# A log-count mask with ScalarE sums, packed sample rows, and the state decay on ScalarE

### What does this kernel compute?

```python
x = x + 0.5 * swiglu(rmsnorm(x, g_ffn1), w_ffn1_in, w_ffn1_out)
qa, ka, va, qg, kg, vg, rg, log_a = project(rmsnorm(x, g_mix), w_in, ...)

# attention, 16 heads x 64: the (window, dilation) patterns (128,1), (512,4), (2048,16), each a
# softmax of its own, combined with weights in proportion to their softmax denominators
o_att = combine_by_denominator(outs, lses)

# gated linear attention, 4 heads, key 128, value 256; for a sample token
S = exp(gt)[..., None] * S + kt[..., :, None] * vt[..., None, :]
o = einsum("bhk,bhkv->bhv", qt, S)

x = x + merge(o_att, o_gla, rg, ...)           # norms, gate, @ w_out
x = x + 0.5 * swiglu(rmsnorm(x, g_ffn2), w_ffn2_in, w_ffn2_out)
y = rmsnorm(x, g_final)
# outputs: y of prompt and sample, keys and values of both, the states of both
```

### What does the change do?

The counts enter the mask once as logarithms: the additive mask becomes log(count) divided by the score scale, and so the exponential already holds the count. ScalarE sums the exponentials as it writes them (`accum_out`), and VectorE's multiply-and-sum in `norm` goes. The multiplication of the sample states by their decay moves from GpSimd to ScalarE, to a fixed place in the plan (`decay`, one slot ahead of `rec`). Sample rows are packed: 8 tokens x 16 feature tiles are one 128 x 128 transpose at the start and at the end, and the two halves of a projection's sample rows are one transpose of 64 rows (after `stage` has put them side by side), with one store in place of two.

```diff
@@ -155,21 +156,24 @@
...
     for b in range(TS):
+        put(s + 2 * b - 1, "decay", b)
         put(s + 2 * b, "rec", b)
...
+    put(by_buf["va", 0] - 2, "log_counts", 0)
     for grp in range(2):
...
         put(s + 3, "nat", ("ka", 1, grp))
-        put(s + 4, "nat", ("va", 2, grp))
-        put(s + 5, "nat", ("ka", 2, grp))
-        put(by_buf["qa", 4 * grp] + 2, "nat", ("qa", 2, grp))
+        if grp:
+            put(s + 4, "nat", ("va", 2, grp))
+            put(s + 5, "nat", ("ka", 2, grp))
+            put(by_buf["qa", 4] + 2, "nat", ("qa", 2, grp))
         for i in range(H_ATT // 2):
@@ -637,16 +644,17 @@
...
                     pe.wait_ge(gains_new, 1)
+                    pe.wait_ge(xs_new, 1)
                 pe.wait_ge(x_in[q], 16)
-                if q == 0:
-                    pe.wait_ge(xs_in, 16)
                 for n in range(4):
...
                     for half in range(2):
-                        pe.transpose(g[:, n, half * P:(half + 1) * P], xn[:, half, f], ident[:, :])
-                    mm = pe.transpose(g[:, n, TP:T], xns[0:TS, f], ident[0:TS, 0:TS])
+                        mm = pe.transpose(g[:, n, half * P:(half + 1) * P], xn[:, half, f], ident[:, :])
                 mm.then_inc(x_turned, 1)
+                if q == 0:
+                    pe.wait_ge(xs_in, 16)
+                    pe.transpose(g1[:, 2, 0:P], xns[:, :], ident[:, :]).then_inc(xs_turned, 1)
@@ -673,9 +681,13 @@
...
                 pe.wait_ge(proj_new, TILES_BEFORE["in", m] + CN_T)
-                cols, n = (slice(half * P, (half + 1) * P), P) if half < 2 else (slice(TP, T), TS)
+                if half == 2:
+                    i = S_ROWS.index((name, grp))
+                    pe.wait_ge(staged, i + 1)
+                    pe.transpose(out[0:AT_T * TS, 0:P], rows_s[:, i % 2, P:P + AT_T * TS], ident[:, :]).then_inc(done, 1)
+                    return
                 for t in range(4):
-                    mm = pe.transpose(out[0:n, t * P:(t + 1) * P], proj[name][:, 4 * grp + t, cols],
+                    mm = pe.transpose(out[:, t * P:(t + 1) * P], proj[name][:, 4 * grp + t, half * P:(half + 1) * P],
                                       ident[:, :])
@@ -949,11 +961,13 @@
             def turn_out(q):
...
                 g = groups[q % 2]
-                for half in range(3):
-                    rows_n, cols = (P, slice(half * P, (half + 1) * P)) if half < 2 else (TS, slice(TP, T))
+                for half in range(2):
                     for n in range(4):
-                        mm = pe.transpose(g[0:rows_n, half, n * P:(n + 1) * P], x[:, 4 * q + n, cols],
+                        mm = pe.transpose(g[:, half, n * P:(n + 1) * P], x[:, 4 * q + n, half * P:(half + 1) * P],
                                           ident[:, :])
+                if q == FO_BLOCKS - 1:
+                    pe.wait_ge(xst_new, FO_BLOCKS)
+                    mm = pe.transpose(g[:, 2, 0:P], xst[:, :, :].rearrange("p k b -> p (k b)"), ident[:, :])
                 mm.then_inc(fin_turned, 1)
@@ -969,11 +983,13 @@
...
             for half in range(3):
-                n, cols = (P, slice(half * P, (half + 1) * P)) if half < 2 else (TS, slice(TP, T))
-                pe.matmul(g0[0:n, 3, half:half + 1], ssq[:, 0, cols], ones[:, 1, :], start=True, stop=False,
-                          skip_group_check=True)
-                mm = pe.matmul(g0[0:n, 3, half:half + 1], ssq[:, 1, cols], ones[:, 1, :], start=False,
-                               stop=True, skip_group_check=True)
+                if half == 2:
+                    pe.wait_ge(sst_new, 1)
+                for part in range(2 if half < 2 else 1):
+                    sums = ssq[:, part, half * P:(half + 1) * P] if half < 2 else (
+                        sst[:, :, :].rearrange("p k b -> p (k b)"))
+                    mm = pe.matmul(g0[:, 3, half:half + 1], sums, ones[:, 1, :], start=part == 0,
+                                   stop=part == 1 or half == 2, skip_group_check=True)
             mm.then_inc(fmean_full, 1)
@@ -1101,16 +1118,17 @@
...
                         act.wait_ge(rowss_out[r], 16 * (n_s[0] // 2))
-                    dst = rows_s[0:TS, r, :]
-                act.activation(dst, bank[0:TS if half == 2 else P, 0:512], ACT.Copy).then_inc(done, 1)
+                    dst = rows_s[0:AT_T * TS, r, 0:P]
+                src = bank[0:AT_T * TS, 0:P] if half == 2 else bank[:, 0:512]
+                act.activation(dst, src, ACT.Copy).then_inc(done, 1)
                 if name == "vg" and half < 2:
...
                 if half == 2:
-                    heads = slice(8 * grp, 8 * grp + 8)
-                    out = {"vg": lambda: rows_v[:, cols], "qa": lambda: rows_q[:, cols],
-                           "ka": lambda: nk_s[0, :, 0, heads, :].rearrange("b h d -> b (h d)"),
-                           "va": lambda: nv_s[0, :, 0, heads, :].rearrange("b h d -> b (h d)")}[name]()
+                    out = {"vg": lambda: rows_v.rearrange("b (f c) -> f b c", c=P),
+                           "qa": lambda: rows_q.rearrange("b (f c) -> f b c", c=P),
+                           "ka": lambda: nk_s[0, :, 0, :, :].rearrange("b (f e) d -> f b (e d)", e=2),
+                           "va": lambda: nv_s[0, :, 0, :, :].rearrange("b (f e) d -> f b (e d)", e=2)}[name]()
                     act.dma_start(out, dst).then_inc(rowss_out[r], 16)
@@ -1122,6 +1140,17 @@
...
                         act.dma_start(out, dst).then_inc(van_out, 16)
+
+            def stage(name):
+
+                i = [n for n, _ in S_ROWS].index(name)
+                if i >= 2:
+                    bank, k = USE["nat", (S_ROWS[i - 2][0], 2, 1), 0]
+                    act.wait_ge(full[bank], k + 1)
+                m = max(i for i, (_, b, t) in enumerate(BLOCKS) if (b, t) == (name, 4))
+                act.wait_ge(proj_new, TILES_BEFORE["in", m] + CN_T)
+                dst = rows_s[:, i % 2, P:P + AT_T * TS].rearrange("p (f b) -> p f b", b=TS)
+                act.activation(dst, proj[name][:, :, TP:T], ACT.Copy).then_inc(staged, 1)
@@ -1184,6 +1212,14 @@
...
                                ACT.Copy).then_inc(done, 1)
+
+            def decay(b):
+                act.wait_ge(a_exp, 1)
+                act.wait_ge(st_in[b % 4], 16 * (b // 4 + 1))
+                for h in range(H_GLA):
+                    st = stream[:, b % 4, h * DV:(h + 1) * DV]
+                    a = act.activation(st, st, ACT.Copy, scale=a_s[:, h, b:b + 1])
+                a.then_inc(decayed, 1)
@@ -1195,11 +1231,15 @@
             def exp(h):
...
                 one, two, t0 = sm[:, h % 2, 0:P], sm[:, h % 2, P:3 * P], 8 * (h % 2)
-                act.activation(one, one, ACT.Exp, scale=HD ** -0.5, bias=tiny[:, t0 + 2:t0 + 3])
-                act.activation(two, two, ACT.Exp, scale=HD ** -0.5, bias=tiny[:, t0 + 3:t0 + 4]).then_inc(e_new, 1)
+                act.activation(one, one, ACT.Exp, scale=HD ** -0.5, bias=tiny[:, t0 + 2:t0 + 3],
+                               accum_out=tiny[:, t0 + 4:t0 + 5])
+                act.activation(two, two, ACT.Exp, scale=HD ** -0.5, bias=tiny[:, t0 + 3:t0 + 4],
+                               accum_out=tiny[:, t0 + 5:t0 + 6]).then_inc(e_new, 1)
             def probs_t(h):
                 bank, done = filled(act, "probs_t", h)
+                if h == 0:
+                    act.wait_ge(masks_new, 1)
                 if h:
@@ -1614,11 +1656,17 @@
...
+            def log_counts():
+                dve.wait_ge(attc_in, 32)
+                for least, gain in ((2.0, math.log(2.0)), (3.0, math.log(1.5))):
+                    link(dve.tensor_scalar(pt[:, :], mult[:, :], least, gain * HD ** 0.5, ALU.is_ge, ALU.mult))
+                    link(dve.tensor_tensor(mask[:, :], mask[:, :], pt[:, :], ALU.add))
+                dve.sem_inc(masks_new, 1)
+
             def score(h):
...
                 if h == 0:
-                    dve.wait_ge(attc_in, 32)
                     taken(dve, "gate", 0, 2)
@@ -1636,10 +1684,6 @@
...
                 dve.wait_ge(e_new, h + 1)
-                dve.tensor_tensor_reduce(one, one, mult[:, 0:P], 1.0, 0.0, ALU.mult, ALU.add,
-                                         tiny[:, t0 + 4:t0 + 5])
-                link(dve.tensor_tensor_reduce(two, two, mult[:, P:3 * P], 1.0, 0.0, ALU.mult, ALU.add,
-                                              tiny[:, t0 + 5:t0 + 6]))
                 link(dve.reciprocal(tiny[:, t0 + 6:t0 + 8], tiny[:, t0 + 4:t0 + 6]))
@@ -1821,17 +1867,19 @@
...
                     a.then_inc(fin_g, 1)
+                    dve.wait_ge(fin_g, q + 1)
+                    dve.tensor_copy(xst[:, 4 * q:4 * q + 4, :], x[:, 4 * q:4 * q + 4, TP:T]).then_inc(xst_new, 1)
+            dve.wait_ge(ssq_new, 16)
+            dve.tensor_tensor(sst[:, :, :], ssq[:, 0:1, TP:T].to_broadcast([P, KT, TS]),
+                              ssq[:, 1:2, TP:T].to_broadcast([P, KT, TS]), ALU.add).then_inc(sst_new, 1)
             dve.wait_ge(froot, 1)
```

(78 more changed lines are left out.)

### Where does the old version spend its time?

The page is one execution under the profiler, slowest core; times in us unless marked ns, Lnnn a source line. Parts: engine busy times, 40 slices in busy tenths (PEclk is TensorE's granted clock), DMA queues, the critical chain, the costliest instruction groups (busy, mean ns, idle before and its releaser), DMA issues.

```text
span 2124.1 us, 40426 instructions
## 1 busy us (share of the span) xinstructions
PE 2072.7 (98%) x16663; PEld 2042.5 (96%) x16663; DVE 1178.6 (55%) x1288; ACT 881.6 (42%) x986; POOL 150.1 (7%) x93
## 2 busy tenths in 40 slices
PE   8999999999999999999999899999999999999997
PEld 7999999999999999999987799999999999999997
DVE  6555555555444445655588977655555555544443
ACT  5433434433344335433245635444443334434332
POOL 0000000000000001005342450000000000000000
PEclk9999999999999999999999899999999999999999
DMA  6655565565555565448876464656666655655553
GB/s 193 189 179 181 165 195 178 179 180 182 180 179 179 166 193 150 143 130 298 287 245 196 136 215 153 195 165 195 179 179 181 181 179 168 188 181 178 178 172 109
DMA packets 199865, 387.52 MB, mean 182 GB/s; under 512 B 14475, under 2 KB 22869, under 8 KB 199493
## 3 DMA queue, kind: packets, MB, share of 16 engines
q1 hardware_dynamic: 193312, 377.80, 57.8%
q10 hardware_dynamic: 5796, 6.53, 0.9%
q0 software_dynamic: 656, 1.74, 0.2%
HBM read 376.91 MB, written 9.11 MB: 182 GB/s over the span
## 4 chain that ended last, share of the span: by engine, by line
PE 88%; DVE 6%; ACT 2%; DMA 2%; issue 1%; POOL 0%; ACTq 0%; SPq 0%; DVEq 0%
PE g L575 28%; PE g L576 28%; PE g L577 28%; DVE wl L1379 2%; ACT wh L992 1%; DMA raw<-in_w_out_dram 1%; PE g L772 0%; DVE dif L1566 0%; DMA out_dram<-stream 0%; PE g L839 0%; DVE am L1589 0%; DMA bcast<-rows_q 0%; PE g L955 0%; PE g L678 0%; DVE sm L1639 0%
## 5 line engine op out<-in xcount | busy, mean ns | idle before, releaser
L1379 DVE TENSOR_TENSOR wl<-raw,wh 128x1024 fp32r<-128x1024 f32 x658 | 819.8, 1256 | 793.2 <-ACT wh L992 793.0
L992 ACT ACTIVATE wh<-raw 128x1024 fp32r<-128x1024 f32 x658 | 689.6, 1055 | 872.9 <-PE g L577 837.4
L575 PE MATMUL g<-xh,wh 128*128 128x264 f32 x3584 | 1030.5, 288 | 15.3 <-DVE va L1533 6.7
L576 PE MATMUL g<-xl,wh 128*128 128x264 f32 x3584 | 1023.3, 286 | 0.0
L577 PE MATMUL g<-xh,wl 128*128 128x264 f32 x3584 | 1022.8, 285 | 0.0
L575 PEld LDWEIGHTS g<-xh,wh 128*128 128x128 f32 x3584 | 680.4, 190 | 21.2 <-DVE wl L1379 16.6
L576 PEld LDWEIGHTS g<-xl,wh 128*128 128x128 f32 x3584 | 679.3, 190 | 0.3
L577 PEld LDWEIGHTS g<-xh,wl 128*128 128x128 f32 x3584 | 677.7, 189 | 0.0
L575 PE MATMUL g<-uh,wh 128*128 128x264 f32 x1408 | 400.9, 285 | 0.0
L576 PE MATMUL g<-ul,wh 128*128 128x264 f32 x1408 | 400.6, 284 | 0.0
L577 PE MATMUL g<-uh,wl 128*128 128x264 f32 x1408 | 400.5, 284 | 0.0
(11 more groups left out here) (235 smaller groups left out, 1160.3 us busy)
## 6 DMA issues: line engine op xcount, KB each, us to landing
raw<-in_w_ffn_in_dram SPq DMA_DIRECT2D x352, 512.0 KB, 4.5
raw<-in_w_ffn_out_dram SPq DMA_DIRECT2D x176, 512.0 KB, 3.7
raw<-in_w_in_dram SPq DMA_DIRECT2D x96, 512.0 KB, 4.0
raw<-in_w_out_dram SPq DMA_DIRECT2D x32, 512.0 KB, 5.0
stream<-in_state_gla_dram SPq DMA_DIRECT2D x8, 512.0 KB, 5.4
bcast<-rows_v SPq DMA_DIRECT2D x8, 512.0 KB, 6.6
out_dram<-stream ACTq DMA_DIRECT2D x8, 512.0 KB, 7.4
stream<-in_cache_att_k_dram SPq DMA_DIRECT2D x8, 512.0 KB, 5.9
```

The costliest lines, as they stand in the source:

```text
L575: pe.matmul(out(n), hi, a, start=first and k == 0, stop=False)
L576: pe.matmul(out(n), hi, b, start=False, stop=False)
L992: act.activation(dst, src, ACT.Copy).then_inc(hi_done, 1)
L1379: dve.tensor_tensor(dst, src, h.bitcast(F32), ALU.subtract).then_inc(lo_done, 1)
```

### How fast was the old version?

| | before |
|---|---|
| median of 3 runs | 2129.31 us (2127.81 to 2131.55) |
| the profiled execution's own time | 2126.48 us |
| its span in the profile | 2124.1 us |
| TensorE matmul busy | 2072.7 us (98%) |
| VectorE busy | 1178.6 us (55%) |
| ScalarE busy | 881.6 us (42%) |
| GpSimd busy | 150.1 us (7%) |
| mean DMA rate | 182 GB/s |

### What was predicted before the run?

TensorE sets the end outside the mixer, VectorE paces the attention stretch. Terms of 8 + 1.6 + 1.5 = about 11 us off 2129.3 gave 2118 us, range 2108 to 2127, chance of faster 0.82.

### What happened to the run time?

Run time went down by 0.76%.

The changed kernel takes 2112.06 us (median of 4 runs, 2110.22 to 2116.27) where the kernel before took 2129.55 us in the same comparison: a ratio of 0.9924 with a 95% interval of 0.9909 to 0.9939, so some 16 us less (17.5 us by the medians). Measured once more beside the experiments, the same kernel gave 0.9930 (0.9910 to 0.9949). Executions of one kernel differ by several microseconds here, and most of that arises in the mixer: two traces of the changed kernel, 4.1 us apart in span, are 3.7 us apart between one weight piece early in the mixer and one behind it; the profiled execution of the changed kernel was its slowest of the four (2116.27 us).

The account below looks back on a forecast made before the run.

Parts of the forecast that it names:

- VectorE's relief: Attention stretch, 1060 to 1215 us: VectorE paces the weight pieces; taking 15.2 us of multiply-and-sum off it gives about 8 us.
- The start: Start of the kernel: eight of the sixteen sample transposes lie on the chain, 0.20 us each, about 1.6 us.
- The last product and the tail: End of the kernel: fewer small transposes, sharing 1 to 2 us with the mixer; the tail a few tenths.
- The mixer's rows: Mixer: fewer small transposes may give part of the 1 to 2 us shared with the last product.
- The decay: Sample states in the mixer: 36.0 us leave GpSimd for ScalarE; no direct gain, since TensorE does not wait for them.
- The way to slower that was feared: Mixer: ScalarE waits for state loads (GpSimd waited 18.7 us); all passed to TensorE, 2137 us; chance of slower 0.07.

### Why was the prediction right, and which terms were mis-sized?

The forecast was 2118 us, 11 us less than before, as the sum of 8 us from VectorE's relief in the attention stretch, 1.6 us at the start, and 1 to 2 us from fewer small transposes and the tail. Measured were 2112.06 us, a ratio of 0.9924 (0.9909 to 0.9939). The main cause was named rightly: it is the multiply-and-sum taken off VectorE. With the whole change but those instructions put back, the kernel took 2124.12 us, against 2111.85 us for the whole in the same comparison: by the ratios 10.6 of the 14.9 us that the whole gave there. The forecast fell short mainly because this term and the start were put too low. As an estimate, 10.6 us for the relief, 1.9 for what is left of the start and 1.7 for the last product and the tail come to 14.2 us.

**VectorE's relief, put at 8 us.** The step was: in the stretch in which the attention heads run, VectorE paces TensorE, so work taken off VectorE shortens it. That held, and the term was somewhat too small for the whole. Between the same two weight pieces (blocks of 128 x 1024 weights) of that stretch TensorE idles for 24.0 us in the whole with the multiply-and-sums put back and for 13.8 us in the whole; each of these pauses of over 1 us ends with a VectorE instruction, and the stretch is 174.8 and 163.6 us long. Two traces alone would not show it, but ten do: the stretch lasts 163.6 to 166.8 us where VectorE is busy in it for 140.5 to 147.6 us, and 171.4 to 175.9 us where it is busy for 148.6 to 157.4 us. Alone on the kernel before the mask gave 6.8 us (ratio 0.9968, 0.9953 to 0.9983), and within the whole 10.6 us by the ratios (0.9930 and 0.9980).

Two things were not in the sum. The first is the clock: over the stretch the granted share was 0.91 with the multiply-and-sums and 0.95 without, and matmuls behind a pause run at the lower level. In that pair of traces it is the smaller part, since 10.1 of the 11.2 us are idle time and only 1.1 us busy time. The second is GpSimd. The two multiply-and-sums were costed at 15.2 us by the rows of one execution; in the other four traces that have them they took 19.5 to 26.0 us, because VectorE stands still while GpSimd works on the cached keys and values. What is taken out comes back in part in the two scalings behind them, which divide the exponentials by their sums: 11.9 to 18.0 us in the five traces with the multiply-and-sums, 19.5 to 29.8 us in the five without. With 23.9 us put back in the whole, these scalings took 17.7 us in place of 25.7, and VectorE was busy in the stretch for 153.44 us in place of 140.49, a difference of 13.0 us.

The trace shows which instructions wait: a scaling of two elements a partition took 1.54 us in place of 0.17 and ended within 0.03 us of GpSimd's product, while the step that adds the mask to scores read from PSUM kept a mean of 419 ns with and 418 without the multiply-and-sums, though some of these ran beside GpSimd too, and a reduction that lay wholly within a GpSimd product took 1.21 us like the others. The Trainium skill, "SBUF — State Buffer", section "Who interferes with whom", says that VectorE and GpSimd share one pair of ports: an instruction of VectorE with two inputs in SBUF contends with a GpSimd instruction that reads SBUF, `tensor_scalar` can take the pair too, and `tensor_reduce` on this chip never contends. By that rule a relief of VectorE beside a busy GpSimd is worth less than the time of the instructions taken out, and the trace agrees: 23.9 us out, 13.0 us less busy.

**The start, put at 1.6 us.** This term was too small. Only the 0.20 us that the chain showed for each of eight sample transposes were counted. What mattered was the whole group: two transposes and a small one took 0.82 us, two transposes alone take 0.48 us (1.94 us for eight). Over the eight groups on the chain that is 2.6 us, and the first product with weights starts at 17.99 us in place of 20.62. The first groups no longer wait for the sample rows, and VectorE's first weight piece starts at 13.60 us in place of 16.53, 2.9 us sooner; the last two groups of eight transposes now wait for the prompt rows instead (3.5 and 0.7 us). The lead is 2.97 us until the first half-step ends, and 1.9 us of it are left early in the mixer. With the packing of the two ends alone, the start and the end together, the kernel took 2122.74 us, 6.8 us less (4.3 to 9.4 by the interval), which is more than its trace accounts for.

**The last product and the tail, inside the 1 to 2 us.** This was sized rightly. Each of the three blocks that turn out rows is 0.43 us shorter, 1.3 us together. From the last update of `x` to the end it is 16.6 us before and 16.2 after, the few tenths that were forecast.

**The mixer's rows, counted with a small gain.** Fewer small transposes for the sample rows of the mixer's projections were to give part of the 1 to 2 us. That is not borne out in general: packing these rows alone made the kernel 4.5 us slower (ratio 1.0021, 1.0010 to 1.0032), and taking it out of the whole cost 4 us, with overlapping intervals. That less work on TensorE has nothing to give while VectorE ends its pauses is an argument and not shown; that it costs something alone is measured, but its cause is open, since one trace of a mixer that varies by microseconds from run to run does not single it out.

**The decay, put at nothing.** Right as far as the runs can tell: moved to ScalarE alone it gave a ratio of 1.0005 (0.9993 to 1.0017), and with it back on GpSimd the whole had 0.9931 (0.9914 to 0.9948) against 0.9930. The way to slower that was feared, ScalarE waiting for the state loads as GpSimd had, did not come: ScalarE's 32 scalings had 0.0 us of idle time before them. At its fixed place in the plan the state had always landed.

The single pair of traces, one of the kernel before and one of the changed kernel, would have taught the wrong thing if its stages had been believed. In it the attention stretch took 166.3 us before and 166.5 after, and the stall at the hand-over to the cached keys shrank from 4.4 to 2.8 us as if the decay had done it. Both were the draw of one execution each: in this pair the two scalings grew from 13.6 to 29.7 us, more than the 15.2 us taken out. Over the whole mixer even this pair shows 6.0 us of gain (424.1 and 418.1 us).

### What carries over to other kernels?

Where TensorE's pauses all end with one engine, take work off that engine first, and do not count on savings elsewhere before that: here fewer transposes on TensorE alone made the kernel 4.5 us slower. Cost a VectorE instruction that runs beside GpSimd by its span in several executions, and expect part of what is taken out to reappear in the next instruction that needs GpSimd to finish. Where executions of one kernel differ by several microseconds, take the change apart from both sides (each part alone, and the whole less each part) before a stage of a single trace is believed.

### What did the runs show of the hardware that was not expected?

Scalings and instructions with two inputs in SBUF, a few hundred nanoseconds long on VectorE, stretched to about the end of a running GpSimd instruction, however small they were: scalings of 128x2 elements took 1.42 to 2.03 us beside GpSimd and 0.17 us without it. Instructions with one of two inputs in PSUM did not stretch (the mask step: 419 ns on average, 0.42 us beside GpSimd), nor did a reduction (1.21 us) or a reciprocal of the same 128x2 elements (0.17 us). A scaling of 128x256 by a value per partition took GpSimd 1141 ns and ScalarE 495 ns on average (36.0 and 13.6 us busy for 32; spans of GpSimd in a profile are rough). ScalarE's sum costs a separate read-out of 189 ns after the exponential, whose own time did not change (397 and 496 ns).
